# In the attention slots of a two-layer backbone, the product of probabilities and values moves ahead of a quarter of a projection

## The chip, the cores and the metric

One Trainium2 chip, one of its cores. The metric is the device time of the whole program in microseconds (us), median of several executions. One more execution is taken with the hardware profiler; its own time and span are given below.

## The reference

The model has two layers over 512 latent tokens and 256 context tokens of width 1024. Only the first, the attention layer, is touched by the change:

```
for q, segments in heads:                     # 16 query heads, 4 key/value groups, head size 128
    logits = q @ k.T * HEAD_DIM ** -0.5       # latent keys (banded or all) and context keys
    p = softmax(concat(logits, sink))
    out = p[latent] @ v[latent] + p[context] @ v[context]
y = concat([ya * silu(ga), yb * silu(gb)]) @ w_out
```

The queries `q` and the gates `g` are projections of the normalised input (`h @ w_in`), RMS-normalised for half of the heads and rotated by a 2-D rotary table. The second layer is a bidirectional Mamba-2 scan. All of it is float32. The kernel gets float32 accuracy from TensorE by splitting each operand into a high and a low part (`hi`, `lo`) and adding three products: hi by hi, hi by lo, lo by hi. That is what `mm3` does.

## The kernel before, in words

Every engine has its program written out by hand, and the engines meet only at semaphores. Each engine takes its instructions in the order of its program, so a wait holds all that stands behind it on that engine.

The attention runs in four rounds `r` (three of them in a hardware loop, the last one written out, with `last` set). A round has four heads, one of each key/value group, and each head has six blocks of 128 queries (two of context, four of latent tokens): 24 slots `s`, and two more at the end in which the pipeline drains. The first two heads of a round are banded, the other two see all keys. In slot `s` TensorE (PE in the profile) does, in the order of `attention(r, last)`:

- `scores(r, s)`: the logits of block `s` into the one bank pair `psS`. It first waits until the exponentials of slot `s - 1` have been read out of `psS`.
- `next_part(r, s, 0, last)`: a slice of the projection of the next head's query (`psC` for context tokens, `psL` for latent tokens) and gate. In the first three heads of a round it is 8 of the 96 matmuls, in the fourth head 6. It does nothing in the last head of the last round. It has waits of its own only where a tile or a bank begins.
- `values(r, (s - 3) // 2)`, in odd slots from 3 to 23: the probabilities of two finished blocks, `s - 3` and `s - 2`, by the values, into `psV`.
- `transposes(r, s - 1)`: the normalised probabilities of block `s - 1` into `psT`.
- `next_part(r, s, 1, last)`: a second slice of the projection.

Now and then the sums of squares for the RMS norm (`square_sums`, L1854) follow. What the other engines do in a slot: VectorE (DVE) takes the row maximum of `psS` (L1262), makes its negative (L1265, L1270), sums modulation products in two slots of six (L1243), takes the reciprocal of the sum (L1281, L1284), in one slot for each head turns the next query by the rotary table (L1144 to L1149), and only then subtracts the high part of the transposed probabilities of block `s - 1` from `psT`, which gives `PTlo` (L1293). ScalarE (ACT) takes the exponential (L727), rounds the high part `PThi` (L740) out of `psT`, and scales by the reciprocal (L757). VectorE also multiplies `psV` with the gate into `Yst` (L1302), and makes the variance `vq` (L1154) of the next query from `psV`.

`values` begins with its waits:

```
pe.wait_ge(s_probs_t_lo, 2 * p + 2)          # PTlo of slot s - 2 is written
if pair:
    pe.wait_ge(s_y_gated, p)                 # psV read for the pair before
if q == 1 and hs in (1, 2):
    pe.wait_ge(s_qk_variance, 2 * r + hs + 2)
```

`PThi` and `PTlo` have room for two blocks. ScalarE waits for `s_pv_done`, which `values` signals, before it writes the first of the next two.

Of the kernel before, what the change touches and what calls it, by code (L numbers as in the profile page):

```python
# [60 lines left out]
def build(nc, io):  # L61
# [480 lines left out]
    def window(b, banded):  # L542

        if b < CT:
            lo = hi = 0
        elif banded:
            lo, hi = max(0, b - CT - 1), min(LT, b - CT + 2)
        else:
            lo, hi = 0, LT
        return lo, hi, SEQ - (hi - lo) * P  # L550

    def due(s, light, heavy):


        for hs in range(GROUPS):
            if s == hs * BLOCKS + (heavy if hs == GROUPS - 1 else light):
                return hs
        return None
# [1231 lines left out]
    def _(pe):  # L1790
        def mm3(out, a_hi, a_lo, b_hi, b_lo, start, stop):

            PE_.matmul(out, a_hi, b_hi, start=start, stop=False, skip_group_check=True)  # L1793
            PE_.matmul(out, a_hi, b_lo, start=False, stop=False, skip_group_check=True)  # L1794
            return PE_.matmul(out, a_lo, b_hi, start=False, stop=stop, skip_group_check=True)  # L1795

        pe.wait_ge(s_constants_made, 4)
        def project(e, kind, part, k0, k1, w, done):

            toks = slice(0, CTX) if part == 0 else slice(CTX, TOK)  # L1800
            out = ctx_bank(e, kind) if part == 0 else psL[kind][:, :]
            shared = isinstance(e, int) and e == 0 and part == 0 and kind == 1
            for i in range(k0, k1):
                k, m = divmod(i, 3)
                hi, lo = weight_buffers(e, kind)
                a = (hi, hi, lo)[m][:, k, :]
                b = (hhi, hlo, hhi)[m][:, k, toks]
                last = PE_.matmul(out, a, b, start=i == 0 and not shared, stop=i == 3 * KT - 1, skip_group_check=True)  # L1808
                if i == 3 * KT - 1:
                    last.then_inc(done, 1)  # L1810

        def ctx_bank_free(e, kind):
            early = isinstance(e, int) and e <= GROUPS
            if kind == 0 and early:
                pe.wait_ge(s_q_ctx_evacuated, e)
                pe.wait_ge(s_tanh_ctx, 1)
            elif kind == 0:
                pe.wait_ge(s_gate_ctx, e - GROUPS)
            elif early and e < GROUPS:
                pe.wait_ge(s_tanh_ctx, e)  # L1820
            else:
                pe.wait_ge(s_q_ctx_evacuated, e + 1)

        def lat_bank_free(e, kind):
            if kind == 0:
                if not (isinstance(e, int) and e == 0):
                    pe.wait_ge(s_q_lat_evacuated, e)
            elif isinstance(e, int) and e <= GROUPS:
                if e:
                    pe.wait_ge(s_tanh_lat, e)  # L1830
            else:
                pe.wait_ge(s_gate_lat, e - GROUPS)

        def tile_ready(w):
            n = made(w) if isinstance(w, int) else w + 1
            pe.wait_ge(s_weight_hi, n)
            pe.wait_ge(s_weight_lo, n)
# [109 lines left out]
        def transposes(r, s):  # L1947
            n = SLOTS * r + s
            lo, hi, a = window(s % BLOCKS, s // BLOCKS < 2)
            pe.wait_ge(s_probs_normed, n + 1)  # L1950
            if s:
                pe.wait_ge(s_probs_t_lo, n)
            for t in range(a // P, TT):
                last = PE_.transpose(psT[:, t * P:(t + 1) * P], PR[:, s % 2, t * P:(t + 1) * P], ident[:])  # L1954
            last.then_inc(s_probs_transposed, 1)

        def values(r, pair):

            hs, q = pair // PAIRS, pair % PAIRS
            p = PAIRS * GROUPS * r + pair  # L1960
            pe.wait_ge(s_probs_t_lo, 2 * p + 2)
            if pair:
                pe.wait_ge(s_y_gated, p)
            if q == 1 and hs in (1, 2):
                pe.wait_ge(s_qk_variance, 2 * r + hs + 2)
            todo = [(c, SEQ // P + c, 0, 2) for c in range(CT)]
            if q:
                b = 2 * q
                (lo0, hi0, a0), (lo1, hi1, a1) = window(b, hs < 2), window(b + 1, hs < 2)
                slot = lambda kt, lo, a: a // P + kt - lo  # L1970
                for kt in range(min(lo0, lo1), max(hi0, hi1)):
                    in0, in1 = lo0 <= kt < hi0, lo1 <= kt < hi1
                    if in0 and in1 and slot(kt, lo0, a0) == slot(kt, lo1, a1):
                        todo.append((CT + kt, slot(kt, lo0, a0), 0, 2))
                    else:
                        if in0:
                            todo.append((CT + kt, slot(kt, lo0, a0), 0, 1))
                        if in1:
                            todo.append((CT + kt, slot(kt, lo1, a1), 1, 2))
            for i, (kt, sl, x0, x1) in enumerate(todo):  # L1980
                x = slice(x0 * P, x1 * P)
                last = mm3(psV[:, x0 * P:x1 * P], Vhi[:, kt, hs * P:(hs + 1) * P],
                           Vlo[:, kt, hs * P:(hs + 1) * P], PThi[:, sl, x], PTlo[:, sl, x], i == 0,
                           i == len(todo) - 1)
            last.then_inc(s_pv_done, 1)

        def next_part(r, s, h, last):

            hs = min(s // BLOCKS, GROUPS - 1)
            if last and hs == GROUPS - 1:  # L1990
                return
            e, w = GROUPS + GROUPS * r + hs + 1, W_HEAD0 + 2 * (GROUPS * r + hs + 1)
            at = 2 * (s - hs * BLOCKS) + h
            if hs < GROUPS - 1:
                i0, i1 = 8 * at, 8 * at + 8
            else:
                i0, i1 = (6 * at, 6 * at + 6) if at < 12 else (72 + 12 * ((at - 12) // 2), 72 + 12 * ((at - 12) // 2) + 12)
                if at >= 12 and h == 1:
                    return
            kind, part, i0 = i0 // 48, i0 // 24 % 2, i0 % 24  # L2000
            i1 = i0 + (8 if hs < GROUPS - 1 else 6 if at < 12 else 12)
            if i0 == 0 and part == 0:
                tile_ready(w + kind)
                ctx_bank_free(e, kind)
            if i0 == 0 and part == 1:
                lat_bank_free(e, kind)
            project(e, kind, part, i0, i1, w + kind, ((s_q_ctx_proj, s_g_ctx_proj), (s_q_lat_proj, s_g_lat_proj))[part][kind])

        def attention(r, last):
            for s in range(SLOTS + 2):  # L2010
                hs, b = s // BLOCKS, s % BLOCKS
                if s < SLOTS:
                    scores(r, s)
                next_part(r, s, 0, last)
                if s >= 3 and s % 2 and s < SLOTS:
                    values(r, (s - 3) // 2)
                if 1 <= s <= SLOTS:
                    transposes(r, s - 1)
                next_part(r, s, 1, last)
                if (h := due(s, 4, 5)) is not None and not (last and h == GROUPS - 1) and (h + 1) % GROUPS >= 2:  # L2020
                    square_sums(2 * r + h + 1, GROUPS + GROUPS * r + h + 1, PAIRS * (GROUPS * r + h) + 1)
                if s == SLOTS + 1:
                    values(r, PAIRS * GROUPS - 1)
# [21 lines left out]
        for nh in range(2):  # L2045
            for c in range(KT - 2 * nh):
                w = W_OUT0 + nh * KT + c
                tile_ready(w)
                for kk in range(2):
# [5 lines left out]
                    for t in range(TT):  # L2055
# [7 lines left out]
                        last = mm3(tok_bank[t], Yhi[:, k, q], Ylo[:, k, q], wh, wl, k == 0, k == HEADS - 1)  # L2063
# [4 lines left out]
                if nh == 0 and c in (4, 6):  # L2068
# [3 lines left out]
                    for k in range(KT):  # L2072
                        pe.wait_ge(s_gate_diag, v * KT + k + 1)
                        last = PE_.matmul(psT[:, k * P:(k + 1) * P], ones[:], dg[:, k, :], start=True,
                                          stop=True, skip_group_check=True)
# [6 lines left out]
        for k in range(KT):  # L2082
# [3 lines left out]
            for t in range(TT):  # L2086
                last = PE_.transpose(ps[:, t * P:(t + 1) * P], XN[:, t, k * P:(k + 1) * P], ident[:])
# [4 lines left out]
        for out, toks in ((psC[0:H2_, 0:CTX], slice(0, CTX)), (psL[0][0:H2_, :], slice(CTX, TOK))):  # L2092
            for k in range(KT):
                pe.wait_ge(s_h_lo, KT + k + 1)
                last = mm3(out, whi[:, 0, k, 0:H2_], wlo[:, 0, k, 0:H2_], h1hi[:, k, toks], h1lo[:, k, toks], k == 0,
                           k == KT - 1)
        last.then_inc(s_dt_projected, 1)
        pe.wait_ge(s_dt_evacuated, 1)
        for t in range(TT):
            last = PE_.transpose(psT[:, t * H2_:(t + 1) * H2_], CTH[0:H2_, t * P:(t + 1) * P], ident[0:H2_, 0:H2_])  # L2100
# [37 lines left out]
        for i in range(4):  # L2138
            for part in range(2):
# [8 lines left out]
                if i == 1 and part == 1:  # L2148
                    pe.wait_ge(s_dt_step, 1)
                    for t in range(LT):  # L2150
                        last = PE_.transpose(psT[0:H2_, t * P:(t + 1) * P], acu[:, CT + t, :], ident[:])
# [132 lines left out]
        for nh in range(2):  # L2284
            for c in range(KT - 2 * nh):
                i = nh * KT + c
                tile_ready(W_OUT1 + i)
                for kk in range(2):
# [6 lines left out]
                    for t in range(LT):  # L2295
# [3 lines left out]
                        last = mm3(tok_bank[t], Y1hi[:, k, q], Y1lo[:, k, q], wh, wl, k == 0, k == HEADS - 1)  # L2299
# [96 lines left out]
```

## Time and profile before

| | before |
|---|---|
| median of 3 executions | 1545.61 us (1539.38 to 1546.23) |
| profiled execution: its time, its span | 1545.61 us, 1543.7 us |
| PE busy, share of the span | 1403.3 us, 91% |
| DVE busy | 935.7 us, 61% |
| ACT busy | 771.3 us, 50% |
| POOL busy | 385.1 us, 25% |

The span is the profiled execution from its first to its last instruction; the time has 1.9 us around it. PE is the matmul stream of TensorE and PEld its weight loads, which overlap it. DVE is VectorE, ACT ScalarE, POOL GpSimd. The attention rounds with the changed line lie between 160 and about 662 us.

### The profile page before, as it was taken

What the parts mean: (1) busy time and instruction counts of PE and PEld (TensorE: products, weight loads), DVE (VectorE), ACT (ScalarE), POOL (GpSimd) and SP (SyncE); (2) the same over time, 40 slices, a digit from 0 to 9 for tenths busy, and PEclk for the clock granted to TensorE, in tenths of its full rate; (3) what the DMA queues carried; (4) which work ended last, traced back from release to release, by engine and by line L of the source; (5) the groups of instructions that cost most, each with busy time, mean ns of one, the idle gap of its engine ahead of it and who ended that gap; (6) DMA issues with size and microseconds to landing.
All of it is one profiled execution on the core that took longest, in us unless ns stands there. A gap on an engine that the chain in (4) does not pass through costs nothing.

```text
span 1543.7 us, 23386 instructions
## 1 busy us (share of the span) xinstructions
PE 1403.3 (91%) x8440; PEld 1235.9 (80%) x8440; DVE 935.7 (61%) x1664; ACT 771.3 (50%) x1568; POOL 385.1 (25%) x324
## 2 busy tenths in 40 slices
PE   4999999999999999789994899999999999987797
PEld 4888898898799889678873788888888888876675
DVE  4596666566656565634124677777877778776222
ACT  4332555555555555523225556565656656564231
POOL 0000021121112111112232251433324143332233
PEclk9999999999999999989997999999999999995899
DMA  9253122111211122045212111111212121110631
GB/s 367 78 172 137 41 75 81 51 51 51 88 65 51 51 71 84 25 158 186 76 35 84 41 55 45 64 51 44 68 41 68 41 68 41 54 68 1 211 128 56
DMA packets 37956, 124.40 MB, mean 81 GB/s; under 512 B 5392, under 2 KB 5648, under 8 KB 37904
## 3 DMA queue, kind: packets, MB, share of 16 engines
q1 hardware_dynamic: 33296, 113.21, 21.2%
q10 hardware_dynamic: 4608, 10.49, 2.2%
q8 instruction: 34, 0.56, 0.1%
q14 instruction: 18, 0.15, 0.0%
HBM read 109.00 MB, written 14.68 MB: 80 GB/s over the span
## 4 chain that ended last, share of the span: by engine, by line
PE 56%; DVE 11%; issue 10%; POOL 9%; ACT 8%; DMA 4%; SPq 1%; DVEq 0%; POOLq 0%; ACTq 0%
PE psL L1808 13%; PE psC L1808 6%; PE psL L2109 5%; PE psS L1793 4%; POOL xw L1771 4%; PE psS L1794 4%; PE psS L1795 4%; DMA Y1raw<-y_spill 3%; PE psT L1954 2%; PE psV L1793 2%; POOL Hlo L1777 2%; PE psV L1795 2%; PE psV L1794 2%; PE psL L1793 2%; PE psL L1794 2%
## 5 line engine op out<-in xcount | busy, mean ns | idle before, releaser
L1655 POOL TENSOR_TENSOR wlo<-wraw,whi 128x1024 fp32r<-128x1024 f32 x64 | 153.1, 2393 | 511.4 <-ACT whi L597 413.4
L1808 PE MATMUL psL<-hhi,whi 128*128 128x512 f32 x304 | 123.5, 406 | 0.0
L1808 PE MATMUL psL<-hlo,whi 128*128 128x512 f32 x304 | 122.5, 403 | 0.0
L1808 PE MATMUL psL<-hhi,wlo 128*128 128x512 f32 x304 | 120.8, 397 | 0.0
L2109 PE MATMUL psL<-h1hi,whi 128*128 128x512 f32 x256 | 103.2, 403 | 0.0
L2109 PE MATMUL psL<-h1hi,wlo 128*128 128x512 f32 x256 | 101.5, 397 | 0.0
L2109 PE MATMUL psL<-h1lo,whi 128*128 128x512 f32 x256 | 101.3, 396 | 0.0
L1771 POOL TENSOR_TENSOR xw<-xt,GP 128x256 f32<-128x256 f32 x80 | 77.7, 998 | 89.5 <-DVE GP L1524 51.7
L1262 DVE TENSOR_REDUCE smax<-psS 128x1 f32<-128x256 f32 (+3 forms) x96 | 68.0, 708 | 51.3 <-PE psS L1795 51.3
L1293 DVE TENSOR_TENSOR PTlo<-psT,PThi 128x256 fp32r<-128x256 f32 (+3 forms) x96 | 68.2, 710 | 50.3 <-ACT PThi L740 48.9
L597 ACT ACTIVATE whi<-wraw 128x1024 fp32r<-128x1024 f32 x54 | 56.6, 1052 | 63.5 <-PE psV L1795 63.5
L1808 PE MATMUL psC<-hhi,whi 128*128 128x256 f32 x280 | 82.8, 296 | 4.7 <-ACT whi L597 2.2
L1808 PE MATMUL psC<-hhi,wlo 128*128 128x256 f32 x280 | 82.1, 293 | 0.0
L1651 POOL TENSOR_TENSOR yrs<-yvv,half 128x1 f32<-128x1 f32 x32 | 33.3, 1039 | 194.6 <-DVE yvv L1481 194.6
L1808 PE MATMUL psC<-hlo,whi 128*128 128x256 f32 x280 | 80.6, 288 | 0.0
L740 ACT ACTIVATE PThi<-psT 128x256 fp32r<-128x256 f32 (+3 forms) x96 | 58.6, 611 | 33.9 <-PE psT L1954 32.4
L757 ACT ACTIVATE PR<-PR,rinv 128x256 f32<-128x256 f32 (+3 forms) x96 | 70.8, 738 | 8.0 <-DVE rinv L1281 4.7
L1793 PE MATMUL psS<-whi,h1hi 128*128 128x256 f32 x256 | 74.3, 290 | 0.0
L941 ACT ACTIVATE X<-psT,GP 128x128 f32<-128x128 f32 x256 | 69.2, 381 | 8.3 <-PE psT L2206 8.3
L1795 PE MATMUL psS<-whi,h1lo 128*128 128x256 f32 x256 | 72.4, 283 | 0.0
L1794 PE MATMUL psS<-wlo,h1hi 128*128 128x256 f32 x256 | 71.8, 281 | 0.0
L727 ACT ACTIVATE PR<-psS,nmax,rq 128x768 f32<-128x768 f32 (+1 forms) x48 | 40.8, 850 | 60.8 <-DVE nmax L1270 60.8
(415 smaller groups left out, 4566.9 us busy)
## 6 DMA issues: line engine op xcount, KB each, us to landing
wraw<-in_w_ssm SPq DMA_DIRECT2D x48, 512.0 KB, 3.3
wraw<-in_w_in SPq DMA_DIRECT2D x40, 512.0 KB, 4.1
wraw<-in_w_out SPq DMA_DIRECT2D x32, 512.0 KB, 3.6
ada<-in_w_ada SPq DMA_DIRECT2D x16, 512.0 KB, 14.3
wraw<-in_w_ada_late SPq DMA_DIRECT2D x16, 512.0 KB, 4.5
X<-in_xc SPq DMA_DIRECT2D x12, 512.0 KB, 9.4
y_spill<-Yst SPq DMA_DIRECT2D x16, 384.0 KB, 2.5
X<-y_spill ACTq DMA_DIRECT2D x16, 384.0 KB, 3.1
```

Source lines behind the costliest of these rows:

```text
L740: A_.activation(PThi[:, a // P:TT, (pb % 2) * P:(pb % 2 + 1) * P], psT[:, a:TOK].rearrange("p (t q) -> p t q", q=P), ACT.Copy).then_inc(s_ ...
L757: A_.activation(PR[:, s % 2, a:TOK], PR[:, s % 2, a:TOK], ACT.Copy, scale=rinv[:, s % 2:s % 2 + 1]).then_inc(s_probs_normed, 1)
L941: last = A_.activation(E[:, x], psT[:, x], ACT.Exp, bias=GP[:, R_LOG + c, d, h:h + 1])
L1262: V_.reduce_max(smax[:, p], psS[:, a:TOK], AX.X).then_inc(s_score_max, 1)
L1293: V_.tensor_tensor(PTlo[:, a // P:TT, q], psT[:, a:TOK].rearrange("p (t q) -> p t q", q=P), f(PThi[:, a // P:TT, q]), ALU.subtract).then_i ...
L1655: G_.tensor_tensor(wlo[:, par], wraw[:, slot], f(whi[:, par]), ALU.subtract).then_inc(s_weight_lo, 1)
L1771: done = G_.tensor_tensor(by_head(xw[:, i % 2, d * GW:(d + 1) * GW], HD), by_head(xt[:, u, :], HD), per_head(GP[:, R_WE + i, d, :], HD), A ...
L1793: PE_.matmul(out, a_hi, b_hi, start=start, stop=False, skip_group_check=True)
L1794: PE_.matmul(out, a_hi, b_lo, start=False, stop=False, skip_group_check=True)
L1795: return PE_.matmul(out, a_lo, b_hi, start=False, stop=stop, skip_group_check=True)
L1808: last = PE_.matmul(out, a, b, start=i == 0 and not shared, stop=i == 3 * KT - 1, skip_group_check=True)
L2109: last = PE_.matmul(out, (whi, whi, wlo)[m][:, q2, k, :], (h1hi, h1lo, h1hi)[m][:, k, toks], start=j == 0, stop=j == 3 * KT - 1, skip_grou ...
```

## The change

In each odd slot from 3 to 23 `values` is called ahead of the first `next_part` instead of behind it. No instruction, no wait and no buffer is added or taken away; the order of the other engines' programs is as it was.

```diff
                 if s < SLOTS:
                     scores(r, s)
-                next_part(r, s, 0, last)
                 if s >= 3 and s % 2 and s < SLOTS:
                     values(r, (s - 3) // 2)
+                next_part(r, s, 0, last)
                 if 1 <= s <= SLOTS:
                     transposes(r, s - 1)
                 next_part(r, s, 1, last)
```

## Rows read from the trace of the kernel before

**Rows 1.** Busy time in three stretches: us, engines (instructions), PEclk, DMA share, GB/s.

```profile
286.30:412.60 126.30, 122.12 (x811) 109.88 (x810) 77.70 (x167) 71.06 (x140) 22.42 (x10) 1.00 0.18 62
...
624.00:662.00 38.00, 25.80 (x156) 22.43 (x155) 19.98 (x39) 20.93 (x34) 5.87 (x3) 0.89 0.15 45
...
662.00:675.00 13.00, 11.02 (x37) 8.68 (x37) 3.46 (x6) 1.68 (x2) 0.00 (x0) 0.66 0.50 171
```

**Rows 2.** Waits of PE, 286 to 413 us: total us, times, longest.

```profile
PE psS L1793 <- ACT PR L727: 2.3, 3, 1.7
...
PE psT L1954 <- ACT PR L757: 1.3, 1, 1.3
...
PE psV L1793 <- DVE PTlo L1293: 0.6, 2, 0.3
```

**Rows 3.** Timeline of PE, round 1: first matmuls of `values`, one transpose. Start, us.

```profile
310.86 0.39 PE L1793 MATMUL psV<-PThi,Vhi 128*128 128x256 f32 x1 [0.21 <-DVE PTlo L1293]
...
320.07 0.39 PE L1793 MATMUL psV<-PThi,Vhi 128*128 128x256 f32 x1
...
330.83 0.29 PE L1793 MATMUL psV<-PThi,Vhi 128*128 128x256 f32 x1
...
341.39 0.28 PE L1793 MATMUL psV<-PThi,Vhi 128*128 128x256 f32 x1
...
350.43 0.28 PE L1793 MATMUL psV<-PThi,Vhi 128*128 128x256 f32 x1
...
372.47 0.28 PE L1793 MATMUL psV<-PThi,Vhi 128*128 128x256 f32 x1
...
381.64 0.38 PE L1793 MATMUL psV<-PThi,Vhi 128*128 128x256 f32 x1 [0.35 <-DVE PTlo L1293]
...
391.29 0.28 PE L1793 MATMUL psV<-PThi,Vhi 128*128 128x256 f32 x1
...
399.55 0.28 PE L1793 MATMUL psV<-PThi,Vhi 128*128 128x256 f32 x1
...
407.30 0.87 PE L1954 MATMUL psT<-ident,PR 128*128 128x128 f32 x6 [1.31 <-ACT PR L757]
```

**Rows 4.** Timeline of DVE, round 1: the writes that `values` waits for.

```profile
309.99 0.82 DVE L1293 TENSOR_TENSOR PTlo<-psT,PThi 128x640 fp32r<-128x640 f32 x1
...
319.35 0.67 DVE L1293 TENSOR_TENSOR PTlo<-psT,PThi 128x512 fp32r<-128x512 f32 x1
...
327.55 0.42 DVE L1293 TENSOR_TENSOR PTlo<-psT,PThi 128x256 fp32r<-128x256 f32 x1
...
340.28 0.15 DVE L1154 TENSOR_SCALAR vq<-psV 128x6 f32<-128x6 f32 x1
...
349.50 0.67 DVE L1293 TENSOR_TENSOR PTlo<-psT,PThi 128x512 fp32r<-128x512 f32 x1
...
371.06 0.15 DVE L1154 TENSOR_SCALAR vq<-psV 128x6 f32<-128x6 f32 x1
...
380.63 0.96 DVE L1293 TENSOR_TENSOR PTlo<-psT,PThi 128x768 fp32r<-128x768 f32 x1 [0.18 <-ACT PThi L740]
...
389.24 0.40 DVE L1293 TENSOR_TENSOR PTlo<-psT,PThi 128x256 fp32r<-128x256 f32 x1
...
398.37 0.96 DVE L1293 TENSOR_TENSOR PTlo<-psT,PThi 128x768 fp32r<-128x768 f32 x1 [0.54 <-ACT PThi L740]
```

**Rows 5.** Chain of waits, round 1: eight projection matmuls, latent and context tokens.

```profile
292.74 1.87 PE psL L1808 x8
...
300.50 0.94 PE psC L1808 x8
```

**Rows 6.** Timeline of PEld, round 1: the weight load of the first `values` row above.

```profile
310.86 0.19 PEld L1793 LDWEIGHTS psV<-PThi,Vhi 128*128 128x128 f32 x1 [0.64 <-DVE PTlo L1293]
```

**Rows 7.** Timeline of DVE and ACT, round 1: work at the head of two chains.

```profile
304.66 0.82 DVE L1262 TENSOR_REDUCE smax<-psS 128x1 f32<-128x640 f32 x1 [0.30 <-PE psS L1795]
...
315.95 0.60 ACT L674 ACTIVATE TH<-psL 128x512 f32<-128x512 f32 x1 [0.48 <-PE psL L1808]
```

## The prediction

> **What bounds the kernel now.** I read the page first for the busy shares: PE is busy for 91% of the span, every other engine far less. Then I cut the span into stages and read the one in which the edited line runs. The four attention rounds follow each other from 160 us, and round r = 1 stands for them: in 126.30 us PE is busy for 122.12 and DVE for 77.70, at a granted clock of 1.00 [rows 1]. The reader is to see that PE sets the pace there and that DVE has 48.6 us to spare. The list of PE's waits in that round says the same from the other side: 2.3, 1.3 and 0.6 us, 4.2 us in all [rows 2]. So what PE does in another order costs nothing, and what makes PE wait costs its full length. The last round is different behind its slot 18: the projections have run out, and from 624 to 662 us PE is busy for 25.80 of 38 us [rows 1].
>
> The third view is the timeline of PE beside that of DVE, for one question: when does `values` of an odd slot start, and when was the last thing it waits for written? That is `PTlo` of slot s - 2, and in slots 11 and 17 the variance `vq` as well. Where PE waits for `PTlo`, it starts 0.05 us behind its end: 309.99 + 0.82 = 310.81 against 310.86 [rows 3, 4]. I call end + 0.05 the ready time.
>
> **What the change moves.** The work of PE is the same. The projection slice that now lies between `scores` and `values` is the cover for DVE's late `PTlo`; afterwards it lies behind `values`. Eight latent matmuls take 1.87 us and eight context matmuls 0.94 [rows 5]; the fourth head of a round has six, which is 1.40 and 0.71. PE then comes to `values` that much sooner, and waits wherever the ready time is later. Behind the waiting matmul stand the projection slice, the transposes of slot s - 1, the second slice and the next scores, in that order; ACT's `PThi` and DVE's next `PTlo` wait for those transposes. The delay with which PE comes to the transposes is ready time + 0.11 (below) + slice - old start of `values`. From [rows 3 to 5], by slot:
>
> - Slot 5 (latent, 8): `values` waited for `PTlo` already and can't start before 310.86. The slice is no longer under that wait: 1.87.
> - Slot 7 (context, 8): ready 320.07, old start 320.07. The slice just covered the wait: 0.94.
> - Slot 11 (latent, 8): ready 340.28 + 0.15 + 0.05 = 340.48. 340.48 + 0.11 + 1.87 - 341.39 = 1.07.
> - Slot 13 (context, 8): ready 350.22. 350.22 + 0.11 + 0.94 - 350.43 = 0.84.
> - Slot 17 (latent, 8): ready 371.26. 371.26 + 0.11 + 1.87 - 372.47 = 0.77.
> - Slot 19 (context, 6): ready 381.64, as now: 0.71.
> - Slot 23 (context, 6): ready 399.38. 399.38 + 0.11 + 0.71 - 399.55 = 0.65 at the transposes. But a little later PE waits 1.31 us for ACT's scaled probabilities [rows 2, 3]. That chain starts with the scores of slot 23, which don't move, so this 0.65 goes into the 1.31. It counts as nothing; without that cover it would be 0.65.
> - Slots 3, 9 and 15: nothing. Slot 9 is the pattern: ready 328.02, new start 330.83 - 0.94 = 329.89, so 1.9 us of slack.
> - Slot 21 (latent, 6): ready 389.69, new start 391.29 - 1.40 = 389.89. Nothing, by only 0.2 us.
>
> The 0.11 is the start behind a wait. The first matmul of `values` takes 0.39 or 0.38 us where it waited and 0.28 where it didn't [rows 3]. Slots 5, 7 and 19 show the 0.39 or 0.38 already and don't pay it again. The weight load waits with its matmul: both start at 310.86 [rows 3, 6]. The Trainium skill (TensorE: Matmul & The Clock Gate, Step-by-step: what each phase is for) has TensorE pull weight loads ahead of matmuls in flight while matmuls keep their order. If that hid the load here, slots 11, 13 and 17 would lose their 0.11, 1.3 us less over four rounds; this row does not show it at a wait.
>
> What else the moved slice touches: it completes the next query's context projection in slots 7 and 13, and would now do so about 2 us later. ACT reads it only in the slot behind, after that slot's exponential, so most of a slot covers it. Where it begins a gate tile (slots 3, 9, 15) its waits for weights and banks are met today and come later. DMA queues are not passed. An earlier `s_pv_done` helps nobody: the transposes stand behind `values` in both orders, and ACT's `PThi` needs both. I take nothing for these.
>
> **Do the delays add up?** Only if each ready time moves with PE. It does where its chain begins with PE's work. For slot 5 it begins with the scores of slot 4: the row maximum at 304.66 had waited 0.30 us for PE, and the rotary step and `PTlo` follow. For slot 7 it begins with the second slice of slot 5: ACT's tanh at 315.95 had waited 0.48 us for `psL` [rows 7]. The chains of 11 and 17 are built like the first, those of 13 and 19 like the second. So every delay pushes the next chain by its own length, and nothing is paid back at the later waits. The 1.7 us wait in slot 1 [rows 2] also starts with PE's own last `values`, and stays.
>
> **The sum.** A round: 1.87 + 0.94 + 1.07 + 0.84 + 0.77 + 0.71 = 6.20 us; slot 23 is covered. Three rounds give 18.6. In the last round the slices of slots 19 to 23 don't exist, so it loses 6.20 - 0.71 = 5.49. Together 24.1 us. All stages behind are started by the last `values` of attention and shift with it. The profiled execution took 1545.61 us (span 1543.7), which is also the median of the three: 1545.6 + 24.1 = 1569.7 us, 1.6% slower.
>
> Bounds of what is not shown. Slot 21 misses its wait by 0.2 us; if it waits by as much, three rounds add up to 0.9. If slot 23 isn't covered, three rounds add 2.0. Without the 0.11 in three slots, 1.3 less. That is 1568.4 to 1572.6. Three executions before spread from 1539.38 to 1546.23, so the likeliest case has 1562 to 1575.
>
> **The rivals.**
>
> *The delays are paid back.* If the DVE and ACT chains keep their own clock instead of PE's, the first delay of a round (1.87) leaves PE behind in slot 7 by more than the 0.94 it would wait there, and so on: only 1.87 is left in each round. 4 x 1.87 = 7.5 us, 1553.1. Against it: both heads of chains in [rows 7] had waited for PE.
>
> *Not slower: PE is not what paces the rounds.* If the loop through scores, maximum, exponential and reciprocal on DVE and ACT set the round, PE's new waits would only replace idle time, and the time would stay at 1545.6. From a round in which DVE had less than 6.2 us free this would decide. It has 48.6, and PE's own idle time is 4.2 us [rows 1, 2], less than the 6.2 that would have to fit. It holds only behind slot 18 of the last round, where the change has nothing to move.
>
> *The clock falls.* The granted clock held 1.00 through waits of 1.7 us. With waits up to 2.1 us in slot 5 and six in each round it might not. In 662 to 675 us the clock averaged 0.66, which is about 4.4 us of full clock lost in 13 [rows 1]. Once in each round that is 17.7 us more: about 1587. The Trainium skill (TensorE: Matmul & The Clock Gate, A second HAM failure mode: psum-queue depth-cycling) describes a kernel whose frequent short idles between groups of matmuls made the clock swing. By that rule this is the outcome; the trace shows full clock in a round with six short waits.
>
> **How the numbers follow.** The sum: 0.80. Paid back: 0.07. Not slower: 0.04. Clock: 0.09. The range 1556 to 1576 holds the first case with its spread and part of the neighbours. A measurement of this kernel tells about 0.5% (7.7 us) from no change. Slower by more: the sum, the clock, and half of the paid back, whose 1553.1 lies at that bound: 0.92. Within it 0.07, faster 0.01.
>
> **What would show it.** Each round longer by about 6.2 us, 126.3 to 132.5. PE's waits for DVE (`PTlo` or `vq`) at the first matmul of `values` in seven slots of a round: about 2.1 (0.21 + 1.87), 0.9, 1.0, 0.7, 0.7, 1.1 (0.35 + 0.71) and 0.5 us in slots 5, 7, 11, 13, 17, 19 and 23 (ready time less new start). The wait of 1.31 us at the transposes shrinks to about 0.7, and the ones for the exponential stay. The granted clock of the rounds stays near 1.00, and the stages from 662 us on take what they took. The prediction is wrong if the waits are there and the rounds are not longer (paid back), if PE's matmuls stretch with the clock below 1.00, or if `PTlo` comes sooner after the scores than now, since DVE would then have been waiting for PE in a way I did not see.

## The result, and the profile after

The changed kernel takes 1581.86 us, median of four executions (1579.87 to 1582.45), against 1545.14 for the kernel before (1539.38 to 1546.23 in four). The ratio is 1.0243, with a 95% interval of 1.0217 to 1.027: 2.4% slower. Forecast were 1569.7 and a range of 1556 to 1576, so the direction was right and the size too small by 12 us. The profiled execution has a span of 1582.0 us against 1543.7: 38.3 us more.

The first view cuts the attention into its four rounds. Of before, round 0 to 3 (the last up to the first matmul of the output projection); the columns are those of [rows 1]:

```profile
157.70:286.60 128.90, 124.20 (x808) 112.18 (x809) 79.35 (x170) 73.54 (x143) 20.27 (x10) 0.97 0.18 59
286.60:412.90 126.30, 122.12 (x810) 109.88 (x809) 77.70 (x167) 71.06 (x140) 22.42 (x11) 1.00 0.18 62
412.90:539.20 126.30, 122.11 (x811) 109.88 (x810) 77.69 (x167) 71.06 (x140) 22.46 (x11) 1.00 0.19 62
539.20:665.00 125.80, 109.90 (x715) 98.62 (x713) 75.72 (x166) 67.99 (x135) 19.65 (x9) 0.96 0.19 63
```

And the same four rounds of the changed kernel:

```profile
158.00:299.60 141.60, 131.78 (x808) 118.07 (x809) 79.39 (x171) 73.52 (x143) 20.27 (x10) 0.93 0.16 54
299.60:432.20 132.60, 123.39 (x810) 110.16 (x810) 77.71 (x167) 71.08 (x140) 22.49 (x11) 1.00 0.17 59
432.20:567.90 135.70, 126.52 (x810) 113.10 (x809) 77.72 (x167) 71.09 (x140) 22.43 (x11) 0.97 0.17 58
567.90:702.60 134.70, 114.22 (x714) 101.64 (x712) 75.63 (x166) 68.11 (x135) 19.72 (x9) 0.93 0.18 59
```

The reader is to see two things. The rounds are longer by 12.7, 6.3, 9.4 and 8.9 us, 37.3 together, so almost the whole loss lies here. And they are not longer by the same amount, although they do the same work: round 1, the only one that keeps its granted clock at 1.00, is longer by 6.3 us, and the prediction's sum for a round was 6.20. The other three lost clock: 0.97 to 0.93, 1.00 to 0.97, 0.96 to 0.93.

In round 1, who PE waits for, against [rows 2]:

```profile
PE psV L1793 <- DVE PTlo L1293: 5.0, 5, 2.1
PE psS L1793 <- ACT PR L727: 2.2, 3, 1.7
PE psV L1793 <- DVE vq L1154: 1.3, 2, 0.8
PE psT L1954 <- ACT PR L757: 0.7, 1, 0.7
```

The waits at `values` rose from 0.6 to 6.3 us, the ones for the exponential stayed, and the one ahead of the transposes of slot 23 shrank from 1.3 to 0.7. One by one, in the timeline of PE in that round, the rows that answer to [rows 3]:

```profile
323.88 0.39 PE L1793 MATMUL psV<-PThi,Vhi 128*128 128x256 f32 x1 [2.06 <-DVE PTlo L1293]
334.98 0.38 PE L1793 MATMUL psV<-PThi,Vhi 128*128 128x256 f32 x1 [0.83 <-DVE PTlo L1293]
356.34 0.38 PE L1793 MATMUL psV<-PThi,Vhi 128*128 128x256 f32 x1 [0.80 <-DVE vq L1154]
367.17 0.38 PE L1793 MATMUL psV<-PThi,Vhi 128*128 128x256 f32 x1 [0.61 <-DVE PTlo L1293]
389.08 0.38 PE L1793 MATMUL psV<-PThi,Vhi 128*128 128x256 f32 x1 [0.51 <-DVE vq L1154]
400.22 0.39 PE L1793 MATMUL psV<-PThi,Vhi 128*128 128x256 f32 x1 [1.07 <-DVE PTlo L1293]
418.67 0.39 PE L1793 MATMUL psV<-PThi,Vhi 128*128 128x256 f32 x1 [0.38 <-DVE PTlo L1293]
426.60 0.87 PE L1954 MATMUL psT<-ident,PR 128*128 128x128 f32 x6 [0.66 <-ACT PR L757]
```

These are the seven waits that were forecast, in slots 5, 7, 11, 13, 17, 19 and 23, and every one now starts with the long first matmul (0.38 or 0.39).

Round 0 shows the rest. The timeline of PE at slot 5, where the wait is as long as in round 1:

```profile
184.97 0.39 PE L1793 MATMUL psV<-PThi,Vhi 128*128 128x256 f32 x1 [2.06 <-DVE PTlo L1293]
...
186.40 0.28 PE L1793 MATMUL psV<-PThi,Vhi 128*128 128x128 f32 x1
...
186.86 0.41 PE L1793 MATMUL psV<-PThi,Vhi 128*128 128x128 f32 x1
...
190.38 0.63 PE L1808 MATMUL psL<-hlo,whi 128*128 128x512 f32 x1
190.81 0.63 PE L1808 MATMUL psL<-hhi,wlo 128*128 128x512 f32 x1
```

And the granted clock around it (windows; the third value from the end is the clock):

```profile
184.00:186.00 2.00, 1.03 (x9) 1.03 (x9) 1.82 (x4) 1.78 (x3) 0.00 (x0) 1.00 0.00 0
186.00:193.00 7.00, 7.00 (x29) 6.12 (x28) 1.57 (x6) 1.69 (x5) 2.37 (x1) 0.54 0.00 0
193.00:194.00 1.00, 1.00 (x5) 0.78 (x5) 0.22 (x1) 0.96 (x2) 0.00 (x0) 0.80 0.00 0
```

About 1.7 us behind the end of the wait the matmuls slow down: 128-column matmuls take 0.41 us instead of 0.28, and 512-column matmuls start 0.43 us apart (190.38, 190.81) where eight of them took 1.87 us, 0.23 apart, in [rows 5]. From 186 to 193 us PE is busy all the time, at a granted clock of 0.54: the lower of the two levels, 1.2 GHz, for most of it. That costs (1 - 0.54) x 7 = 3.2 us, and 0.2 more in the us behind it: 3.4. The same happens in slot 5 of rounds 2 and 3 and in slot 11 of round 0. What the rounds lost beyond the sum says the same: 12.7 - 6.20 = 6.5 us in round 0 with its two falls, 9.4 - 6.20 = 3.2 in round 2, 8.9 - 5.49 = 3.4 in round 3. Four falls at 3.4 us make at most 13.6, the sum's 24.1 makes 37.7, against 37.3 measured in the rounds. The last 1.0 of the 38.3 lies outside them.

The clock does not always fall at the same place. In round 2 it is down before the first matmul behind the wait starts. That matmul takes 0.58 us where the others behind a wait take 0.39 (timeline, and the windows before and behind 456.2 us):

```profile
456.43 0.58 PE L1793 MATMUL psV<-PThi,Vhi 128*128 128x256 f32 x1 [2.06 <-DVE PTlo L1293]
```

```profile
451.00:456.20 5.20, 3.37 (x22) 2.80 (x20) 3.85 (x9) 2.47 (x6) 0.00 (x0) 1.00 0.00 0
456.20:463.10 6.90, 6.67 (x26) 6.29 (x27) 2.65 (x7) 2.94 (x6) 2.37 (x1) 0.51 0.00 0
```

In round 3 the fall comes 1.0 us behind the end of the wait, in slot 11 of round 0 about 0.1 us behind it, and in round 1, with the same seven waits, not at all.

### The profile page after: what moved, and what is told of

Same layout as the page of the kernel before. It is cut to its first block, busy times and chain, and to the rows that moved or that the text cites. A ratio compares the mean times of both kernels' runs of the same rounds, so it can differ in the third digit from the quotient of the medians.

```text
span 1582.0 us, 23386 instructions
## 1 busy us (share of the span) xinstructions
PE 1421.7 (90%) x8440; PEld 1249.7 (79%) x8440; DVE 935.7 (59%) x1664; ACT 771.8 (49%) x1568; POOL 385.6 (24%) x324
## 4 chain that ended last, share of the span: by engine, by line
PE 55%; DVE 15%; issue 10%; ACT 9%; POOL 8%; DMA 3%; SPq 1%; DVEq 0%; POOLq 0%; ACTq 0%
PE psL L1808 13%; PE psL L2109 5%; PE psS L1793 4%; PE psC L1808 4%; PE psS L1794 3%; PE psS L1795 3%; POOL xw L1771 3%; PE psV L1793 2%; PE psV L1795 2%; PE psV L1794 2%; POOL Hlo L1777 2%; PE psL L1793 2%; DVE smax L1262 2%; PE psL L1795 2%; PE psL L1794 2%
## 5 line engine op out<-in xcount | busy, mean ns | idle before, releaser
L1793 PE MATMUL psV<-PThi,Vhi 128*128 128x256 f32 (+1 forms) x224 | 69.5, 310 | 27.5 <-DVE PTlo L1293 22.1
L1793 PEld LDWEIGHTS psV<-PThi,Vhi 128*128 128x128 f32 x224 | 46.4, 207 | 33.7 <-DVE PTlo L1293 28.4
```

## The experiments

Each ratio is to the kernel before, executed beside the run on the same chip: 1545.49 us (median of 13) for slot 5 alone, all slots but 5, every wait filled and the slots that should cost nothing; 1544.64 (23) for slot 5 filled and the three runs with `PTlo` ahead of the rotary step; 1544.66 (17) for the last two. A run has four executions where no other number is given.

**Slot 5 alone.**

```diff
-                next_part(r, s, 0, last)
-                if s >= 3 and s % 2 and s < SLOTS:
+                early = s == 5
+                if s >= 3 and s % 2 and s < SLOTS and early:
+                    values(r, (s - 3) // 2)
+                next_part(r, s, 0, last)
+                if s >= 3 and s % 2 and s < SLOTS and not early:
                     values(r, (s - 3) // 2)
```

> Values ahead of the slice in slot 5 alone. Clock theory (the waits cost the sum of the prediction, and what is over it is TensorE at half clock behind the long wait of slot 5): 4 x 1.87 = 7.5 us of waits, and 3 to 5 us more in each round in which the clock falls; with three such rounds, as the profile after shows, 1545.1 + 7.5 + 3 x 3.1 = about 1562, with four 1565. Rival (the excess grows with the number of waits in a round, whichever they are): about 1545.1 + 7.5 + 7.5/24.1 x 13 = 1557, with no stretch of half clock in slot 5. Third (the waits are larger than summed, no matter the clock): the round without a fall is longer by more than 1.9.

Measured: 1561.69 us (1557.55 to 1566.81), ratio 1.0114 (1.0089 to 1.0138). In the profiled execution, 1557.55 us, round 1 is 129.70 long, 3.4 over before, and the clock falls behind slot 5 in all four rounds, for a shorter time. Windows of round 1 and of the stretch behind its wait, which ends at 312.76:

```profile
288.50:418.20 129.70, 123.62 (x810) 111.30 (x810) 77.68 (x167) 71.12 (x140) 22.41 (x11) 0.99 0.18 61
...
315.00:318.00 3.00, 3.00 (x11) 2.58 (x10) 0.40 (x3) 0.96 (x3) 1.24 (x1) 0.52 0.00 0
```

3.4 is 1.9 of delay and 1.5 of clock. So one long wait in each round is enough to lose clock, and the rival's "no fall in slot 5" is out. That the median meets the 1562 of the clock theory is partly luck: that figure has three falls at 3.1 us, the trace has four at 1.5, which makes 1545.5 + 7.5 + 6.0 = 1559. The profiled execution is the fastest of the four. Its mean granted clock is 0.962, that of the other three 0.955 to 0.958, so they lost more clock than it did; where, is not on record.

**The same, with PE kept busy in the wait.** The order of the run before, and ahead of `values` in slot 5 (two lines that leave out the last head of the last round are not shown):

```diff
+                fill = {5: 17}.get(s, 0)
+                if fill:
+                    pe.wait_ge(s_q_lat_evacuated, GROUPS + GROUPS * r + hs + 1 + (b == 5))
+                for _ in range(fill):
+                    PE_.matmul(psL[0][:, 0:CTX], identr[:], hhi[:, 0, 0:CTX], start=True, stop=True,
+                               skip_group_check=True)
```

> Values ahead in slot 5 alone, as in the run with slot 5 alone, with 17 idle matmuls ahead of its wait (work that the reference does not need). The delay of 1.9 us in each round stays, only PE is busy in it. Clock theory: no stretch of half clock in slot 5, 1545.3 + 7.5 = 1553, about 9 us under the 1561.7 of the same order without the idle matmuls. Rival (the excess has another cause than the clock): 1561.7 again.

Measured: 1553.48 us (1549.63 to 1556.95), ratio 1.0068 (1.0041 to 1.0096). Windows of rounds 1 and 2, and the filled wait in the timeline of PE:

```profile
286.00:414.20 128.20, 124.20 (x828) 112.06 (x827) 77.71 (x167) 71.08 (x140) 22.48 (x11) 1.00 0.18 61
414.20:542.30 128.10, 124.10 (x827) 111.92 (x826) 77.72 (x167) 71.08 (x140) 22.35 (x11) 1.00 0.18 61
```

```profile
308.03 2.19 PE L2020 MATMUL psL<-hhi,identr 128*128 128x256 f32 x17
310.25 0.39 PE L1793 MATMUL psV<-PThi,Vhi 128*128 128x256 f32 x1
```

The delay of 1.8 to 1.9 us a round is all there, the clock is at 1.00, and 8 us are gone. The mean granted clock of all four executions is 0.962 to 0.965; the kernel before, beside them, has 0.961 to 0.966. Seventeen matmuls that compute nothing of use make the kernel faster than waiting does. This separates the two parts: the order costs its delay, and the idle time behind it costs clock.

**All slots but 5.** `early = s != 5` in the first diff.

> Values ahead in every odd slot but 5. Clock theory: 3 x 4.33 + 3.62 = 16.6 us of waits and at most one fall of the clock (slot 11), so 1561.7 to 1565. Rival (excess in proportion to the waits): 1545.1 + 16.6 x 37/24 = about 1571.

Measured: 1569.96 us (1563.78 to 1575.85), ratio 1.0149 (1.011 to 1.0189). I had expected 1561.7 to 1565 and at most one fall, and that missed; the rival's figure of 1571 is nearer. Its mechanism is not what the trace shows. Round 0 is 133.30 long, 4.4 over before and as summed (6.20 - 1.87 = 4.33); rounds 1 and 2 are 133.90 and 133.80, 7.6 and 7.5 over. The extra 3.2 is again a fall, now at slot 11, in rounds 1, 2 and 3. The timeline of PE there in round 1, and the windows around it:

```profile
343.18 1.39 PE L1854 MATMUL psV<-ones,SQ 128*128 128x1 f32 x12
...
346.30 0.38 PE L1793 MATMUL psV<-PThi,Vhi 128*128 128x256 f32 x1 [0.80 <-DVE vq L1154]
```

```profile
346.00:353.00 7.00, 6.70 (x28) 6.12 (x29) 2.99 (x8) 2.94 (x6) 3.65 (x2) 0.58 0.00 0
```

The wait is only 0.80 us, but PE has just spent 1.39 us in one-column matmuls for the square sums. Whether they matter is not shown: the same slot, behind the same 1.39 us and with the same wait of 0.80, kept its clock in round 1 of the changed kernel and in round 0 here. So neither the length of one wait nor the place decides alone, and a fall that is cured in one slot can turn up in another. What decides between rounds stays open.

**All slots, every wait filled.** The changed order everywhere, with `fill = {5: 17, 7: 7, 11: 7, 13: 5, 17: 4, 19: 9, 23: 4}` and none in the last head of the last round.

> The changed order in all slots, with idle matmuls (identity by one slice of hhi into a latent bank that nobody reads then) put ahead of the waits of values, a little shorter than each wait, so that PE is busy where it waited. Work that the reference does not need is added, none is left out. Clock theory: the delays stay (24.1 us) and the clock does not fall: 1569 within 2. Rival (the excess of 13 us is not the clock's): 1582 as in the changed kernel.

Measured: 1570.94 us (1566.65 to 1574.98), ratio 1.0153 (1.0131 to 1.0175), 11 us under the changed kernel and within 2 us of the 1569.7 that the sum had given. Windows of rounds 0 to 2:

```profile
157.20:293.70 136.50, 131.15 (x862) 118.02 (x862) 81.09 (x172) 73.47 (x143) 22.26 (x10) 0.99 0.17 57
293.70:426.20 132.50, 129.46 (x861) 116.49 (x861) 77.62 (x168) 71.09 (x140) 22.31 (x11) 1.00 0.18 60
426.20:556.90 130.70, 129.29 (x861) 116.49 (x862) 76.05 (x166) 71.10 (x140) 20.49 (x11) 1.00 0.19 61
```

No fall behind a filled wait in any of them. The mean granted clock of the four executions is 0.961 to 0.965, that of the changed kernel 0.955 to 0.959. Round 1 has the 6.2 us of the sum. (PE has an idle "issue" of 1.7 us at the jump back of the loop, in place of the 1.7 us for the exponential, so that round 0 seems longer and round 2 shorter. The longer loop body may be the reason; no run tests it. The sum over the three is 399.7 - 381.5 = 18.2, and 18.6 was summed.)

**The slots that should cost nothing.** `early = s in (3, 9, 15, 21)`.

> Values ahead in slots 3, 9, 15 and 21 alone, where the ready time lies before the new start. Both theories: no wait, no change, 1545 within 2 us. If the order as such cost anything (a worse pairing of matmuls, banks or the other engines' reads), these slots would show it: four of eleven moves, up to 4/11 of 37 = 13 us.

Measured: 1545.21 us (1540.14 to 1548.18 in ten), ratio 0.9992 (0.9977 to 1.0007). Rounds 1 and 2 are 126.30 long, as before. The order as such is free: where the operands are ready, `values` may stand on either side of the slice.

**Taking the cause away in the changed kernel.** VectorE's `PTlo` ahead of the rotary step, ScalarE's scaling ahead of the next query's work (shortened):

```diff
+                (the block "if 1 <= s <= SLOTS:" that writes PTlo)
                 if not skip(hs := due(s, 4, 5)):
                     rope(tile(hs))
-                (the block "if 1 <= s <= SLOTS:" that writes PTlo)
...
+                (the block "if s < SLOTS:" that scales PR by rinv, L757)
                 if (hs := due(s, 4, 5)) is not None and not (last and hs == GROUPS - 1):
                     gate_ctx(GROUPS + GROUPS * r + hs + 1)
```

> The changed order, with PTlo ahead of the rotary step on VectorE and the scaling of the probabilities ahead of the next query's work on ScalarE. Wait theory: PTlo of slot 3 is there before slot 5 asks, so slot 5 loses 2.2 us of wait (1.9 + the 0.4 of before) and its falls of the clock; slots 7, 11 (vq), 13, 17 (vq) and 19 stay as they are. Before the transposes of slot 23 the wait of 1.31 goes and its 0.65 counts. 3 x (3.97 - 0.66) + 3.3 = 13.2 us over before, 1558, and 1.5 to 3 us more for each fall of the clock in slot 11, up to 1570. Rival (slot 5 does not wait for the rotary step): 1582 less the 1.31, about 1578.

Measured: 1573.65 us (1570.69 to 1578.86), ratio 1.0192 (1.016 to 1.0223). The wait of 2.1 us in slot 5 is gone, and so is its fall of the clock: `PTlo` behind the rotary step was what it waited for. But 1558 to 1570 had been expected. Rounds 0 to 2 are 135.1, 136.2 and 134.8 long. Round 0 (clock 0.99) is over before by 6.2 instead of 3.3: with VectorE in this order, PE waits up to 1.3 us for the last `PTlo` of the round, and the one for `vq` in slots 11 and 17 grows to 1.1. In rounds 1 and 2 the clock falls at slot 11, already in the wait for `vq`: the matmuls that end it, at 346.74 and 482.99 us, take 0.58 us.

**The same two moves without the change.**

> The order of before, with PTlo ahead of the rotary step on VectorE and the scaling of the probabilities ahead of the next query's work on ScalarE. Wait theory: PE's 0.36 in slot 5 and the 1.31 ahead of the transposes of slot 23 go: 3 x 1.67 + 0.4 = 5.4 us, 1540. Rival (the rotary step becomes late for the next query instead): 1545 or more.

Measured: 1545.27 us (1539.62 to 1547.98 in twelve), ratio 1.0003 (0.999 to 1.0017). The gain was expected and did not come. PE's waits in round 1:

```profile
PE psS L1793 <- ACT PR L727: 1.9, 4, 0.6
PE psV L1793 <- DVE PTlo L1291: 1.7, 2, 1.3
```

The 1.31 us ahead of the transposes is gone and a 1.3 us wait for `PTlo` at the last `values` of the round has taken its place. The longest wait for the exponential has gone from 1.7 to 0.6 us too, for a reason that the next runs show. The round is 125.70 long, 0.6 under before, and the median does not show it.

**And the modulation sum moved to slot 24.** The statement at L1312 from `s == SLOTS + 1` to `s == SLOTS`, ahead of `PTlo`, beside the two moves above.

> As the run before it, and the sum of the modulation columns (L1312, 1.59 us of VectorE between the last gated product of a round and the first row maximum of the next) moved into slot 24, where VectorE waits 2.07 us for PThi. Wait theory: PE's wait of 1.67 us for the first exponential of a round shrinks by about 1.6, three or four times: 5 to 6 us more than the run before it, 1534. Rival (ScalarE's tanh or another engine ends that wait next): as the run before it, 1540.

Measured: 1548.69 us (1541.01 to 1553.95 in twelve), ratio 1.0034 (1.0015 to 1.0052): slower. The wait for `PTlo` in slot 25 went from 1.3 to 3.0 us, and the clock fell at it in rounds 1 and 2. VectorE was idle for 2.07 us there in the kernel before, because `PThi` was not written yet, but for only 0.35 us once ScalarE was earlier. And the sum took 2.16 us in its new place, not 1.59. Its length is not its own. The sum beside GpSimd's work at that time, in the kernel before and here (where it stands in L1289):

```profile
286.34 2.39 POOL L1655 TENSOR_TENSOR wlo<-wraw,whi 128x1024 fp32r<-128x1024 f32 x1 [3.75 <-ACT whi L597]
287.16 1.59 DVE L1312 TENSOR_TENSOR mod<-modp,cols 128x8 f32 x1
```

```profile
281.87 4.68 POOL L1655 TENSOR_TENSOR wlo<-wraw,whi 128x1024 fp32r<-128x1024 f32 x2 [20.55 <-ACT whi L597]
282.08 2.16 DVE L1289 TENSOR_TENSOR mod<-modp,cols 128x8 f32 x1
```

In both, the sum of eight columns ends when one of GpSimd's operations of about 2.4 us ends (288.73 against 288.75; 281.87 + half of 4.68 = 284.21 against 284.24). In the run before this one it took 0.35 us for the same reason, at the tail of such an operation, which is why the exponential came sooner there.

**The modulation sum ahead of the gated product, alone.** The order of before, and L1312 still in slot 25, but ahead of the gated product (L1302) instead of behind it:

```diff
+                if s == SLOTS + 1:
+                    (wait and V_.tensor_tensor(mod[...], modp[:], ...) as at L1312)
                 if s >= 3 and s % 2:
...
-                if s == SLOTS + 1:
-                    (the same)
```

> The order of before, and one move on VectorE alone: the sum of the modulation columns (L1312, 1.59 us) at the end of a round goes ahead of the last gated product, where VectorE waits 3.1 us for PE's last values. Wait theory: PE's wait of 1.67 us for the first exponential of a round shrinks by 1.6 at three round ends, and the start of the output projection comes 1.6 us sooner in the last round if that waits for VectorE: 4.8 to 6.4 us, 1539 to 1540. Rival (another engine ends that wait next, as with the earlier attempt): 1545.

Measured: 1540.21 us (1532.54 to 1544.21 in twelve), ratio 0.9966 (0.9951 to 0.9981). The round is 124.70 long, 1.6 under before. PE's longest wait of the old round, 1.7 us for the first exponential, is gone. The interval lies under 1, so the gain of 0.3% is real, though small. In its new place the sum meets no work of GpSimd and takes 0.16 us:

```profile
282.57 0.16 DVE L1299 TENSOR_TENSOR mod<-modp,cols 128x8 f32 x1
285.28 2.41 POOL L1655 TENSOR_TENSOR wlo<-wraw,whi 128x1024 fp32r<-128x1024 f32 x1 [3.74 <-ACT whi L597]
```

So what was taken away is less a sum of 1.6 us than its meeting with GpSimd. (The sum stands in L1299 here.)

**That, and ScalarE's scaling first.**

> As the run before it, and on ScalarE the scaling of the probabilities ahead of the next query's work, with VectorE's order else untouched. Wait theory: the wait of 1.31 us ahead of the transposes of slot 23 goes in three rounds: up to 3.9 us more, about 1536. Rival (what the earlier attempts showed: PTlo of slot 23 becomes the next to be late for the last values of the round, and the exponential for slot 6): no gain over the run before it, 1540.

Measured: 1534.47 us (1533.1 to 1536.12 in six), ratio 0.9933 (0.9917 to 0.9949): 0.7% faster than the kernel before, and 3% under the changed kernel's median. PE's waits in round 1, and the round:

```profile
PE psS L1793 <- ACT PR L727: 0.8, 3, 0.3
PE psV L1793 <- DVE PTlo L1293: 0.6, 2, 0.4
```

```profile
284.80:408.00 123.20, 121.82 (x810) 109.87 (x809) 77.41 (x167) 71.07 (x140) 22.41 (x11) 1.00 0.19 64
```

4.2 us of waits [rows 2] have become 1.4, and the round went from 126.30 to 123.20. The wait for `PTlo` at the last `values` did not come. The moved sum stands behind that `PTlo` in VectorE's order and can't have made it sooner, so the 1.3 us of the earlier attempts came from putting `PTlo` ahead of the rotary step.

## Why the prediction was wrong in its size

**What bounds the kernel: right.** PE paces the rounds; each microsecond that it waits is a microsecond of time.

**Which slots wait, and how long: right.** With a shift of 13.03 us from the first scores of round 1 before (286.62) to those after (299.65) and the delays added one after the other, the sum puts the first matmuls of `values` at 334.97, 356.32, 367.13, 389.01, 400.16 and 418.61 in slots 7, 11, 13, 17, 19 and 23. The trace has 334.98, 356.34, 367.17, 389.08, 400.22 and 418.67. The forecast waits of 2.1, 0.9, 1.0, 0.7, 0.7, 1.1 and 0.5 read 2.06, 0.83, 0.80, 0.61, 0.51, 1.07 and 0.38. The read waits are up to 0.2 us shorter although the starts agree. The profile counts idle time from the modelled end of the matmul before, which may be why.

**Slots 3, 9, 15 and 21 free, slot 23 covered: right.** The control run with the four free slots moved nothing. Ahead of the transposes of slot 23 the wait shrank from 1.31 to 0.66.

**The delays add up: right.** Round 1 is longer by 6.3 us for 6.20 summed, and nothing is paid back later.

**The 0.11 for the start behind a wait: right.** Slots 11, 13 and 17 went from 0.28 to 0.38.

**The clock: the step that failed.** The likeliest case kept the granted clock of the rounds near 1.00, on the ground that it had held through waits of 1.7 us. The fall stood among the rivals with a chance of 0.09 and 4.4 us in each round, 17.7 in all. It came, in the changed kernel four times in three rounds, at 3.2 to 3.4 us each, 13 to 14 us in all. With the sum's 24.1 that is the measured 38.3 within about 1 us. The measured 1581.9 lies between the two cases. That rival was the one to weigh more. The Trainium skill (TensorE: Matmul & The Clock Gate, A second HAM failure mode: psum-queue depth-cycling) describes a kernel in which short idles between groups of matmuls made the clock swing. The trace agrees: the granted clock of three rounds in four dropped by 0.03 or 0.04.

The argument against the rival was weak in a way that the trace before could have shown. The round had 4.2 us of waits, the longest 1.7; the change was forecast to make seven at `values`, five of them new and one of 2.1 us. To say that full clock is safe there was to go beyond the rows. And the stretch from 624 to 662 us, at 0.89 in [rows 1], holds a fall at a wait of 1.08 us, in slot 19 of the last round, in which PE had waited 1.67 us for the exponential just before:

```profile
633.52 0.58 PE L1793 MATMUL psV<-PThi,Vhi 128*128 128x256 f32 x1 [1.08 <-DVE PTlo L1293]
```

**The range.** It was built from the spread of the first case and reached to 1576. The clock case at 1587 was outside it at 9 in 100. Had the range taken in even a part of that case it would have held the result.

## What to carry to other kernels

When a matmul that waits for another engine is moved ahead of one that doesn't, take the cover's length and the ready time of each operand from the two timelines. That gives the delays to a tenth of a microsecond. Then ask a second question of its own: does TensorE now stand idle where it did not, and does the clock stay up? Give that a price and a real chance in every forecast that adds idle time to a stage at full clock. Here it was a third of the loss. And read the list of waits for the work that another engine does ahead of what TensorE needs: moving one small sum out of such a place, and one scaling ahead of less urgent work, brought 0.7%, while none of the orders of TensorE's own instructions tried here brought anything. Look at what a third engine does at that moment before an instruction's length is taken for its cost: the sum that took 1.59 us beside GpSimd took 0.16 us alone.

## What the runs showed of the hardware that I had not expected

- TensorE's clock fell anywhere from the last 0.2 us of the wait (round 2, slot 5: first matmul at 456.43, already slow) to 1.7 us behind its end, in the middle of full work (round 0: 184.97 the first matmul, 186.65 the first slow one). The same seven waits gave two falls in round 0, one each in rounds 2 and 3, and none in round 1.
- A fall cost 3.2 to 3.4 us in the changed kernel and 1.5 with only slot 5 moved (a granted clock of 0.54 over 7 us and of 0.52 over 3).
- Matmuls that nobody needs, in a wait of 2.1 us, kept the clock up and saved 8 us of 1562 (four waits filled), and 11 of 1582 with all filled.
- With all waits filled, TensorE showed an idle "issue" of 1.7 us at the jump back of the loop. The kernel before and the run with only slot 5 filled had none there.
- VectorE's sum of eight columns took 0.16 us where GpSimd did nothing, and else 0.35, 0.54 to 0.57, 1.59 or 2.16 us. All but the 0.16 end within 0.05 us of the end of one of GpSimd's operations on 128 x 1024 elements.
